# Inference trunk on one Trainium2 core: first stage by rows, gate weights split there, head 0 and out gate reordered, a second raw weight buffer

### What does this kernel compute?

```python
def _rmsnorm(x, g):
    return x * lax.rsqrt(jnp.mean(x * x, axis=-1, keepdims=True) + EPS) * g

h = _rmsnorm(x, g_mix)
proj = h @ w_in      # columns: q_a k_a v_a i_pre f_pre o_a | qkv_b a_b beta_b z_b | gate_a gate_b
ha, C, n, m = _mlstm(q_a, k_a, v_a, i_pre + b_igate, f_pre + b_fgate, C, n, m)
ha = _head_rms(ha) * g_norm_a * sigmoid(o_a)
cv, conv_buf = _causal_conv(qkv_b, conv_buf, conv_w);  cv = silu(cv)
q_b, k_b = _l2norm(cv[q part]), _l2norm(cv[k part]);   v_b = cv[v part]
g = -exp(a_log) * softplus(a_b + dt_bias);             beta = sigmoid(beta_b)
hb, S = _gated_delta(q_b, k_b, v_b, g, beta, S)        # chunked, a triangular solve in each chunk
hb = _head_rms(hb) * g_norm_b * silu(z_b)
x += (sigmoid(gate_a) * (ha @ w_pa) + sigmoid(gate_b) * (hb @ w_pb)) @ w_out
x += square(relu(rmsnorm(x) @ w_up)) @ w_down
x += sigmoid(rmsnorm(x) @ w_pg) * (p @ w_pp);          y = rmsnorm(x)
```

### What was edited?

A. **First stage by rows.** ACT squares each chunk of `xrow` (128 tokens by 1024 channels), DVE sums along the free axis, ACT takes the square root, DVE the reciprocal and writes it on a diagonal (`DG`). PE multiplies each block of `xrow` by its chunk's diagonal, which turns and scales it in one fp32 product; ACT makes `hhi` out of the bank with g_mix as the scale, DVE `hlo`. The plain transposes for `XT` stay, in banks 6 and 7, between the scaled products. The load of g_mix moves to ACT's queue.

B. **Gate weights.** Their clearing (POOL), four DMAs, cast (ACT) and subtraction (DVE) move into the first stage; the buffers `GWH` and `GWL` share memory with two tiles of the delta stage (`b_xp`, `b_cv`). In the delta stage SP now issues head 0's K slab first.

C. **Head 0.** PE: K, Q, two groups of V, norm of K, V's last, two groups of Z, norm of Q, p1, Z's last, two groups of the next head's K, the replicas, K's last. SP: slabs K, Q, V, Z ahead of `gate.stores`, and the next head's K after p1. DVE: `split` of the next K ahead of `lower`; `last_states`, `unit` and the split of the next Q slab ahead of `substitute`. ACT: `columns` and the z gates earlier. The last wait of the gate part moves to the end of PE's `first_turn`.

D. **Loop turns 1 to 6, DVE.** `out_gate(h - 1)` goes ahead of `split(h + 1, ...)`.

E. **mLSTM stage.** Two raw buffers for slabs instead of one.

```diff
     def prologue():
+        def scaled(g, k):                      # PE
+            n = KT * g + k
+            if n >= 6:
+                pe.wait_ge(s_hlo, n - 5)
+            for i, c in enumerate(chunks_of(g)):
+                w = rows(c)
+                if k == 0:
+                    pe.wait_ge(s_dg, c + 1)
+                ins = pe.matmul(psum[n % 6][:, L * i:L * i + w], xrow[0:w, c, k * P:k * P + P],
+                                DG[0:w, c, 0:w], start=True, stop=True)
+            ins.then_inc(s_h, 1)
...
+        for c in range(3):                     # ACT
+            square(c)
+            raws(c)
+        root(0)
+        for c in range(3, 6):
+            square(c)
+        act.wait_ge(s_gm, 16)
         for g in range(NG):
+            for k in range(KT):
+                if g < NG - 1 and k in (2, 4, 6):
+                    raws(3 * g + 2 + k // 2)
+                high(g, k)
+            if g < NG - 1:
+                root(g + 1)
+            if g == 0:
+                for c in range(6, NCH):
+                    square(c)
+            if g == 1:
+                act.wait_ge(s_w, 64)
+                act.activation(GWH[:], gwr[:], ACT.Copy).then_inc(s_gh, 1)
...
+        def reduce(c):                         # DVE
+            w = rows(c)
+            dve.wait_ge(s_sq, c + 1)
+            dve.tensor_reduce(ssq[0:w, c:c + 1], sq[c % 3][0:w, :], AX_X, ALU.add).then_inc(s_ss, 1)
+        def low(g, k):
+            dve.scalar_tensor_tensor(hlo[:, k, a:a + w], psum[n % 6][:, 0:w], gm[:, k:k + 1],
+                                     hhi[:, k, a:a + w], ALU.mult, ALU.subtract).then_inc(s_hlo, 1)
...
     def delta():                               # SP
+        slab(0, K_, 0, 0)
         gate.loads(sp)
-        slab(0, K_, 0, 0)
...
         slab(0, V_, 2, 0)
+        slab(0, Z_, 3, 0)
         gate.stores(sp)
...
-        slab(0, K_, 3, 1)
...
         row(1, 2)
-        slab(0, Z_, 4, 0)
+        slab(0, K_, 4, 1)
...
                                                # DVE, loop turn
+            if scan:
+                out_gate(h - 1)
             if nxt:
                 split(h + 1, 1, h, K_)
-            if scan:
-                out_gate(h - 1)
...
                                                # DVE, head 0
         scaled_k(0)
+        split(0, 4, 0, V_)
         lower(0)
...
         spread(0)
-        split(0, 4, 0, V_)
+        last_states(0)
+        unit(0, Q_, QN)
+        split(1, 1, 0, Z_)
         substitute(0)
         expand(0)
-        last_states(0)
-        unit(0, Q_, QN)
-        split(1, 1, 0, K_)
...
     def mlstm():
-        WS = Weights(sb, sem, "a_w", per=NJ)
+        WS = Weights(sb, sem, "a_w", per=NJ, raw_slots=2)
```

More of the change, by code:

```diff
@@ new lines, in root, with high @@
+                        def root(g):
+                            act.wait_ge(s_ss, 3 * g + 3)
+                            for n, cols in ROOTS[g]:
+                                ins = act.activation(rs[0:n, cols], ssq[0:n, cols], ACT.Sqrt, scale=1.0 / D, bias=eps[0:n, :])
+                            ins.then_inc(s_root, 1)
+                        def high(g, k):
+                            a, w = GROUPS[g]
+                            n = KT * g + k
+                            act.wait_ge(s_h, n + 1)
+                            act.activation(hhi[:, k, a:a + w], psum[n % 6][:, 0:w], ACT.Copy, scale=gm[:, k:k + 1]).then_inc(s_hhi, 1)
@@ new lines, in _ @@
+                        raw_copy(dve, 1, 2, dve.tensor_copy)
+                        diagonals(0)
+                        for c in range(3, 6):
+                            reduce(c)
+                        dve.wait_ge(s_gm, 16)
+                        for g in range(NG):
+                            for k in range(KT):
+                                if g < NG - 1 and k == 6:
+                                    raw_copy(dve, 1, 3 * g + 5, dve.tensor_copy)
+                                low(g, k)
+                            if g < NG - 1:
+                                diagonals(g + 1)
+                            if g == 0:
+                                for c in range(6, NCH):
+                                    reduce(c)
@@ L1211, in first_turn @@
                                 whole(0, Q_, g, 0, 1)
+                            for g in range(2):
+                                whole(0, V_, g, 0, 2)
                             pe.wait_ge(s_mask, MASKS)
@@ L1468, in first_turn @@
                             exps(-2, K_)
+                            gate.columns(act)
                             silu(0, Q_, QN)
@@ L1474, in first_turn @@
                                 copy_out(0, V_, g)
-                            gate.columns(act)
                             first_tap(0, 0, V_)
+                            for g in range(2):
+                                z_gate(0, g, False)
                             decays(0)
@@ L1736, in rest @@
                             masks(h)
-                        gate.weights(dve)
                         WS.split_hi(dve, 0, 0, FB)
```

239 lines of the change are left out of this document (108 added, 131 removed).

### What does the profiler show before the change?

How to read it: one execution, slowest core, us unless ns; L and a number is a source line. 1 busy time by engine, 2 the same in 40 slices (tenths; PEclk the granted TensorE clock), 3 DMA queues, 4 the chain that set the end, 5 groups by cost and what they waited for, 6 DMA issues and landing times.

```text
span 2829.0 us, 40488 instructions
## 1 busy us (share of the span) xinstructions
PE 2615.4 (92%) x16191; PEld 2542.3 (90%) x16191; DVE 1168.1 (41%) x1930; ACT 645.5 (23%) x1322; POOL 636.1 (22%) x321
## 2 busy tenths in 40 slices
PE   3779999999998799999589999999999999999997
PEld 2769999999997799998489999999999999999897
DVE  4565556556544143453421312654223123134534
ACT  4535454545444111111100000011001000010112
POOL 2332121221210111110122321442212212212421
PEclk7889999999999899999799999999999999999998
DMA  3131221122201316523611211211111111111211
GB/s 131 27 94 43 63 71 54 40 70 63 63 9 31 94 39 95 86 48 53 123 45 44 101 45 44 101 45 45 45 45 45 45 39 52 45 38 45 68 35 67
DMA packets 235322, 165.33 MB, mean 58 GB/s; under 512 B 23211, under 2 KB 222443, under 8 KB 235151
## 3 DMA queue, kind: packets, MB, share of 16 engines
q1 hardware_dynamic: 217414, 154.69, 19.7%
q10 hardware_dynamic: 17792, 8.95, 2.3%
HBM read 135.84 MB, written 27.76 MB: 58 GB/s over the span
## 4 chain that ended last, share of the span: by engine, by line
PE 46%; DVE 2%; issue 1%; DMA 1%; POOL 1%; ACT 0%; POOLq 0%; DVEq 0%; ACTq 0%
PE bank L227 41%; PE bank L239 4%; PE bank L2609 1%; DVE t_rlo L2745 0%; DMA t_w_raw<-in_w_in_dram 0%; PE bank L2646 0%; POOL t_w_lo L216 0%; DVE t_rhi L2742 0%; DVE hlo L2771 0%; DVE hhi L2768 0%; POOL t_rlo L2457 0%; DMA t_rraw<-HB 0%; PE bank L2521 0%; DVE hraw L2915 0%; DVE t_x L2837 0%
## 5 line engine op out<-in xcount | busy, mean ns | idle before, releaser
L216 POOL TENSOR_TENSOR t_w_lo<-t_w_raw,t_w_hi 128x1024 fp32r<-128x1024 f32 x112 | 270.0, 2411 | 953.1 <-DVE t_w_hi L211 953.1
L227 PE MATMUL bank<-t_rlo,t_w_hi 128*128 128x384 f32 (+1 forms) x1248 | 409.5, 328 | 4.6 <-issue 4.6
L227 PE MATMUL bank<-t_rhi,t_w_lo 128*128 128x384 f32 (+1 forms) x1248 | 409.4, 328 | 2.5 <-issue 2.5
L227 PE MATMUL bank<-t_rhi,t_w_hi 128*128 128x384 f32 (+1 forms) x1248 | 409.2, 328 | 0.0
L227 PE MATMUL bank<-hhi,t_w_lo 128*128 128x384 f32 (+1 forms) x1224 | 399.6, 327 | 2.5 <-POOL t_w_lo L216 2.5
L227 PE MATMUL bank<-hhi,t_w_hi 128*128 128x384 f32 (+1 forms) x1224 | 399.7, 327 | 0.0
L227 PE MATMUL bank<-hlo,t_w_hi 128*128 128x384 f32 (+1 forms) x1224 | 399.5, 326 | 0.0
L227 PE MATMUL bank<-hhi,b_w_lo 128*128 128x384 f32 (+1 forms) x768 | 272.1, 354 | 11.4 <-POOL b_w_lo L216 11.4
L227 PE MATMUL bank<-hhi,b_w_hi 128*128 128x384 f32 (+1 forms) x768 | 253.8, 330 | 0.0
L227 PE MATMUL bank<-hlo,b_w_hi 128*128 128x384 f32 (+1 forms) x768 | 253.5, 330 | 0.0
L227 PEld LDWEIGHTS bank<-t_rlo,t_w_hi 128*128 128x128 f32 x1248 | 236.1, 189 | 5.2 <-issue 5.1
(11 more groups left out here) (377 smaller groups left out, 4346.2 us busy)
## 6 DMA issues: line engine op xcount, KB each, us to landing
b_w_raw<-in_w_in_dram SPq DMA_DIRECT2D x32, 512.0 KB, 4.0
t_w_raw<-in_w_up_dram SPq DMA_DIRECT2D x32, 512.0 KB, 3.9
t_w_raw<-in_w_down_dram SPq DMA_DIRECT2D x32, 512.0 KB, 3.9
a_w_raw<-in_w_in_dram SPq DMA_DIRECT2D x24, 512.0 KB
t_w_raw<-in_w_in_dram SPq DMA_DIRECT2D x16, 512.0 KB, 3.7
b_gam<-ROWS_B SPq DMA_DIRECT2D x8, 576.0 KB, 5.0
b_kb<-ROWS_B SPq DMA_DIRECT2D x8, 576.0 KB, 3.6
b_eg<-ROWS_B SPq DMA_DIRECT2D x8, 576.0 KB, 3.5
```

The costliest lines, as they stand in the source:

```text
L216: pool.tensor_tensor(self.lo[j % 2][:, 0:kt, :], self.raw[j % self.rs][:, 0:kt, :], self.hi[j % 2][:, 0:kt, :], ALU.subtract).then_inc(sel ...
L227: ins = pe.matmul(out, a[:, k, :], b[:, k, :], start=(start and k == 0 and i == 0), stop=(stop and k == kt - 1 and i == 2))
```

### How long did it take before?

| | |
|---|---|
| median of three runs | 2828.61 us (2827.95 to 2834.41) |
| profiled execution, its own time | 2830.69 us |
| its span on the profile | 2829.0 us, 40488 instructions |
| mean granted clock of TensorE | 0.963 of full speed |
| PE busy | 2615.4 us, 92% of the span |
| DVE, ACT, POOL busy | 1168.1, 645.5, 636.1 us |

### What was expected?

The tensor engine, busy 2615 of 2829 us, was taken as the bound, so gains come from its waits or half-clock time. Terms 25 + 2 + 8 + 17.9 = 52.9 off the 2828.6 median gave 2776, range 2764 to 2796.

### Faster or slower?

Run time went down by 2.3%.

The changed kernel takes **2764.55 us** (median of four runs, 2762.98 to 2770.55) against 2830.27 for the kernel before in the same comparison: a ratio of 0.977, interval 0.975 to 0.979. That is 65.7 us less, where 52.9 were forecast; 2776 was the forecast, and the time lies 0.6 us inside the lower end of its range (2764 to 2796). The profiled execution took 2770.55, the slowest of the four; its span is 2768.9 us, 60.1 less than the span before.

The account below looks back on a forecast made before the run.

Parts of the forecast that it names:

- First stage and gate weights, 25: First stage and its seam: XT store ends the stage, first gate product at 51.5 instead of 76.48, 25 us gained.
- the 50 to 53 that the text gave as its sign: End of the first stage: first gate product expected at 50 to 53 us, with the XT store landing last.
- the 58 that it called wrong: End of the first stage: a first gate product after 58 us would show the prediction wrong.
- The 1.2 us carried into head 0: Start of the delta stage: DVE stands about 1.2 us for the Q slab, since the gate product comes earlier.
- Head 0, 2 net: Delta stage, head 0: p1 ends 12.5 us earlier after the product, 10.8 lost after p1; net taken as 2 us.
- Out gate, 8.0: Loop heads 1 to 6: waits at the third transposes fall from 10.4 us in all to 0.4 each, 8.0 gained.
- mLSTM, 17.9: mLSTM stage: a second raw buffer removes 12.7 us of low-half waits and 5.2 of half clock, 17.9 gained.
- Rival (b): mLSTM stage: wait only moves to the output gate's second half, about 3 instead of 17.9, total 2791; chance 0.14.
- (a): Head 0 pays in full, 12.5 us instead of 2, total 2765; chance 0.12.
- (d): Reordered out gate: third transposes still wait for a DVE late from its unit norm, total 2784; chance 0.05.
- (e): First stage through head 0: short products and the 15.6 us gap keep PE at 1.2 GHz, total 2851; chance 0.03.
- (c): First stage: a chain of small steps costs 10 us more than its rows, total 2786; chance 0.15.

Follow-up runs that it names:

- head0_old: The changed kernel with part C undone (head 0 in its old order on PE, SP, DVE and ACT), everything else kept: 2768.77 us, 0.9807 of before.
- k_slab_early: The changed kernel with the next head's K slab issued right behind the sample states in SP's queue: 2756.74 us, 0.9771 of before.
- raw_two: The kernel before with part E alone, two raw buffers for the mLSTM slabs: 2812.74 us, 0.9970 of before.
- changed_again: The changed kernel itself, unaltered, in another execution: 2762.52 us, 0.9747 of before.
- k_low_early: k_slab_early with POOL making the next head's K low half before it masks p1, not after: 2753.32 us, 0.9713 of before.
- all_early: k_low_early plus diagonals early, XT store in two parts and DVE's cast of head 0's Z slab early: 2747.10 us, 0.9696 of before.

### Why was the prediction right, and where it was off?

**First stage and gate weights, 25.** Right in mechanism and, where the clock holds, to 0.2 us: the store ends the stage and the product comes at 51.32. That it is as close as 0.2 is luck: the store took 14.2 us to land where 12.3 stood, and from its landing to the product went 1.0 instead of 2.5. In the profiled execution the gain was 18.7, inside the bounds, through the bound that I had named (a group of products at half clock); 57.78 is outside the 50 to 53 that the text gave as its sign, and 0.2 short of the 58 that it called wrong. Where the text puts the group's products at 5.8 us, they took 8.07 at full clock; PE sets that pace, since ACT waits 0.47 us for each bank. A block of six records with 64 rows in its last two takes 1.00 us there, one with 128 rows throughout about 0.7 (12 records in 1.50 at 31.86 of the changed kernel). The store hid that. What decides the clock of the third group is **open**. In ten profiled executions with the new first stage it fell to half within the group in five (group 14.0 us in the changed kernel, 12.3 to 12.7 in the four others). It held in all three with early diagonals and in two of the seven without; that may be the missing wait of 1.9 us or chance, and no run here tells.

On the table loads the trace after agrees with the trace before: the load of the root's table took 1.28 us, began at 14.41 right behind ACT's copy (ended at 14.40), and the root began at 15.71, 0.02 behind its end. The drain that the Trainium skill, ScalarE: Activation LUTs, "What ACT_TABLE_LOAD costs", adds to each switch is not seen.

**The 1.2 us carried into head 0.** DVE's cast of the Q slab begins 15.5 us after the gate product (73.29), before 14.2 (90.64): 1.3 later, about as forecast. In five of the nine executions with early gate weights DVE stands 1.0 to 1.4 us for the slab, as the text has it. In the profile it stands under 0.1, because the gate products, granted 0.53 from 58 to 64, themselves end 1.2 later. With the old order head 0 lost 1.9 (head0_old against before).

**Head 0, 2 net.** 4.0 in the profile. p1 came 11.5 us earlier against the product (12.5 forecast); then 7.5 were lost (10.8 forecast). The 12.5 does not follow from the terms that stand with it: 8.7 + 10.8 + 4 less 0.9, 0.6, 4.6, 1.5 and the group of 4.2 is 11.7, and 10.5 with the 1.2 carried in. Step by step after p1: `lower` at 6.4 (6.6 forecast), low half made at 18.5 (19.2), PE's wait 13.4 (15.6), expansion ended at 35.4 (38.5). So the queue order was read right and k_slab_early shows it; the largest mis-sized term is the half clock of the two K groups behind the wait, put at 2.9 us. It lasted 3 us, which costs 1.5, as the stretches after the wait show (granted clock in the third column from the end); the replicas, put at 2, ran at full clock and took 1.2:

```profile
152.80:155.80 3.00, 2.99 (x9) 2.99 (x10) 2.97 (x2) 0.00 (x0) 0.00 (x0) 0.50 0.63 165
155.80:161.00 5.20, 5.20 (x31) 5.20 (x31) 3.35 (x7) 0.50 (x1) 2.47 (x1) 1.00 0.02 6
```

```profile
162.62 1.19 PE L1195 MATMUL bank<-b_d,b_bo 128*128 128x512 f32 x4
```

Of the 3.1 us by which the expansion ended earlier than put, 0.7 stood already when the low half was made, 1.4 is the clock behind the wait and 0.8 the replicas; 0.2 is left. Z's wait for DVE's conv of Q, put at 4.6, was 4.55.

**Out gate, 8.0.** 8.1.

**mLSTM, 17.9.** 21.3: the waits were 12.7, so half clock and what follows cost 8.6 where 5.2 stood in the sum. Rival (b) is out: no wait at the other half in any kernel with two buffers. But the size goes with how late the slab lands: with 6.6 us of waits the stage gains 6.8. The Trainium skill, DMA: Bandwidth & Descriptors, "Issuing engines are not separate DMA queues", states that DMAs run on the same 16 engines, whichever engine starts them, which spoke for (b). Here the slab needed no share in the busy stretch, since it left ahead of it (issued at 1055.37 in raw_two, 12.7 us sooner than in the kernel before, and landed 3.8 later; the next ones, at 1078.43 and 1080.15, took 12.0 and 15.7 to land).

**What the sum lacked: 7.5 us** in a stage that the change does not touch, through PE's program having become longer. With it and 1.0 at the merge the terms are 18.7 + 4.0 + 8.1 + 21.3 + 1.0 + 7.5 - 0.4 = 60.2, the difference of the spans but for rounding. The other 5.6 of the 65.7 lie between the profiled execution and the median; changed_again, with the clock held, has a span of 2761.4.

**What was luck.** The four terms of the forecast measured 52.1 in the profile where 52.9 stood, because errors cancel: the first stage fell 6.3 short by its clock, and head 0, out gate and mLSTM gave 5.5 more. Rivals (a) and (d) are out by the 4.0 of head 0 and the waits of 0.4, (e) by a granted 1.00 from 64 to 118 us. (c) came about two thirds of its size, by the clock and not by the small steps that it names.

### What carries over to other kernels?

Read a moved DMA together with what stands ahead of it in its queue and behind its consumer on the engine: one line in SP's queue was worth 7.3 us. When one path of a stage is shortened, look for the transfer that is last next; early diagonals gained nothing until the store was split. When small steps of DVE come to stand beside POOL's long ones, look at their lengths again. And compare the stages that a change does not touch: if one of them moves, the place of its code may have moved, and eight instructions of padding tell.

### What did the runs show of the hardware?

A loop can cost more or less by where it begins in the engine's program: one or two waits on issue per turn, 0.9 to 1.6 us and 2.3 to 2.8 us. The second, with half clock behind it, stood in all three profiles with the old PE program and in none of the eleven where it had moved, by 8 instructions or by the change. Other places were not tried.

The Trainium skill, Runtime: NRT & Kernel Launch, "Instruction fetch mechanics", states that instructions are fetched in blocks of 256 and that PE holds 2048 of them. By the same section a taken branch to a block outside the current window forces a fetch. Counted in the compiled programs, the feed-forward loop is 2346 PE instructions long, so it would not fit, and it begins 253 instructions into a block of 256 in the kernel before, 5 with the four transposes, 190 in the changed kernel (if the program itself begins at a block's edge). That agrees with a second fetch right after the first in the kernel before alone; the traces show the waits, not the fetches.

Small steps of DVE were held up beside POOL: in k_low_early and all_early the first two products of the substitution (128 x 18 and 128 x 27) took 1.5 to 2.3 us instead of 0.2, and each ended within 0.05 us of the POOL instruction beside it (2.4 to 3.1 us long). No run took POOL's work away to test it.

The clock of one and the same program fell to half in one execution and held in another, at the same products (0.50 and 1.00 granted, 14.04 and 8.07 us): a gain of 6 us that only one execution shows is not yet one.
